# A fused layer of three token mixers: another deal of the weight stream's units, and score steps in two halves

**Profiler page.** How to read it: one execution, slowest core, us unless ns; L and a number is a source line. 1 busy time by engine, 2 the same in 40 slices (tenths; PEclk the granted TensorE clock), 3 DMA queues, 4 the chain that set the end, 5 groups by cost and what they waited for, 6 DMA issues and landing times.

```text
span 664.5 us, 9756 instructions; the slowest of 8 cores (661.2 to 664.5 us)
## 1 busy us (share of the span) xinstructions
PE 593.9 (89%) x4080; PEld 347.9 (52%) x4080; DVE 170.5 (26%) x328; ACT 152.9 (23%) x326; POOL 20.1 (3%) x23
## 2 busy tenths in 40 slices
PE   4589989999999986999999999999988889996674
PEld 2135567756556653644566556666655556851121
DVE  2211333232221246321591314000123232021002
ACT  1112354323232320312111211111344412200010
POOL 1000200000000000000000000000000000000000
PEclk9989999999999999799999999999999999999999
DMA  8999996969999999699999999999999999999994
GB/s 255 341 342 334 348 333 223 305 204 327 347 342 346 344 308 319 224 306 323 344 337 344 343 314 331 333 339 343 326 316 334 333 299 334 321 296 345 343 349 153
DMA packets 29565, 210.12 MB, mean 316 GB/s; under 512 B 3409, under 2 KB 3537, under 8 KB 4305
## 3 DMA queue, kind: packets, MB, share of 16 engines
q1 hardware_dynamic: 29522, 209.50, 94.5%
HBM read 208.96 MB, written 0.52 MB: 315 GB/s over the span
## 4 chain that ended last, share of the span: by engine, by line
PE 64%; DMA 23%; DVE 6%; ACT 5%; issue 1%; SPq 0%; DVEq 0%; ACTq 0%
PE ps L894 24%; DMA raw<-stream 23%; PE ps L1030 7%; PE ps L911 6%; PE ps L1009 5%; PE ps L1010 4%; PE ps L1011 4%; PE ps L965 3%; PE ps L966 2%; PE ps L967 2%; PE ps L925 2%; ACT sq_scrap L692 2%; DVE tr L1316 1%; ACT tr L743 1%; PE ps L939 1%
## 5 line engine op out<-in xcount | busy, mean ns | idle before, releaser
L894 PE MATMUL ps<-raw,own 128*64 128x512 f32 x832 | 201.8, 613 | 15.6 <-DMA raw<-stream 13.2
L894 PEld LDWEIGHTS ps<-raw,own 128*64 128x64 f32 x832 | 54.2, 139 | 108.1 <-issue 81.5
L1316 DVE SCALAR_TENSOR_TENSOR tr<-ps,nw,tr 128x512 fp32r<-128x512 f32 (+1 forms) x48 | 31.6, 659 | 147.3 <-ACT tr L743 147.3
L761 ACT ACTIVATE ut<-ps,nw 128x512 f32<-128x512 f32 (+1 forms) x48 | 29.6, 616 | 146.6 <-PE ps L1011 146.6
L911 PEld LDWEIGHTS ps<-raw,q 128*64 128x64 f32 x768 | 43.6, 138 | 33.1 <-issue 29.7
L911 PE MATMUL ps<-raw,q 128*64 128x128 f32 x768 | 52.6, 279 | 6.8 <-DVE tr L1316 5.6
L965 PE MATMUL ps<-tile,tr 128*128 128x256 f32 (+3 forms) x160 | 55.8, 349 | 0.0
L1009 PE MATMUL ps<-pt_hi,xh 128*128 128x256 f32 (+3 forms) x160 | 53.3, 333 | 0.7 <-DVE mark L1408 0.7
L1030 PE MATMUL ps<-raw,ut 128*64 128x128 f32 x768 | 52.3, 279 | 0.0
L966 PE MATMUL ps<-tile,tr 128*128 128x256 f32 (+3 forms) x160 | 50.7, 317 | 0.0
L967 PE MATMUL ps<-tile,tr 128*128 128x256 f32 (+3 forms) x160 | 50.6, 316 | 0.0
(11 more groups left out here) (175 smaller groups left out, 486.6 us busy)
## 6 DMA issues: line engine op xcount, KB each, us to landing
raw<-stream SPq DMA_DIRECT2D x197, 1024.0 KB, 10.4
raw<-stream SPq DMA_DIRECT2D x2, 512.0 KB, 15.9
ik_raw<-ikw SPq DMA_DIRECT2D x1, 640.0 KB, 22.7
x_again<-own_rows SPq DMA_DIRECT2D x1, 512.0 KB, 3.3
out<-o_rows SPq DMA_DIRECT2D x2, 256.0 KB, 2.0
cst<-consts SPq DMA_DIRECT2D x1, 130.0 KB, 4.3
nw<-norms SPq DMA_DIRECT2D x1, 20.0 KB, 3.3
post_row<-post_w SPq DMA_DIRECT2D x1, 8.0 KB
```

The costliest lines, as they stand in the source:

```text
L761: nc.scalar.activation(dst, src, ACT.Copy, scale=nw[:, col:col + 1]).then_inc(u_ready, 1)
L894: ins = mm(ps[T * par:T * par + T, GROUP_BANKS[p], :], rows[:, k, :], w[:, GC * par:GC * par + GC], start=k == 0, stop=k == units_of(name) ...
L1316: V.scalar_tensor_tensor(out=lo, in0=ps[:, KEYS, 0:columns(m)], scalar=nw[:, col:col + 1], in1=hi.bitcast(F32), op0=ALU.mult, op1=ALU.subt ...
```

**Timings so far.**

- time, median of the runs: 667.63 us (lowest 667.09)
- profiled execution: 666.27 us, span of its slowest core 664.5 us
- spans of the eight cores: 661.2 to 664.5 us, mean granted clock 0.983 to 0.990
- TensorE (PE): 593.9 us busy, 89% of the span
- VectorE (DVE), ScalarE (ACT), GpSimd (POOL): 170.5, 152.9 and 20.1 us busy
- read from HBM: 208.96 MB, 315 GB/s over the span
- the stream's queue: 94.5% of the 16 engines' span

**Computes.**

```python
h = rms_norm(x, pre_norm_w)
z = h @ w_in            # rq rk rv rg | aq ak av ag | iq ik iw | mq mg | three branch gates
y_ret = silu(rg) * head_group_norm(retention(rq, rk * 128**-0.5, rv), ret_gn_w)
y_dsa = silu(ag) * dsa_attention(aq, ak, av, iq, ik, iw * 16**-0.5, top_k=128)   # indexer picks keys
y_mem = silu(mg) * memory_cross_attention(mq, mem, mem_norm_w, w_mem_kv)         # 256 memory tokens
merged = sigmoid(g_ret) * (y_ret @ w_up_ret) + sigmoid(g_dsa) * (y_dsa @ w_up_dsa) \
       + sigmoid(g_mem) * (y_mem @ w_up_mem)
out = x + rms_norm(merged @ w_o, post_norm_w)
```

**Patch.**

- The account in `make_schedule` now follows more: when bank MISC, the turned keys, the tiles and the group banks come free, and when a pair can land at the earliest. `even_schedule` takes the backlog from 2.0 to 11.75 whose account ends first. More fillers are the least behind a key step of retention and sparse attention (2 for 1).
- A score step comes in two halves, before and behind the transposes of the next keys. For mem both stand ahead of them, behind a filler.
- The second token tile of a pair is turned a key step later. An empty place follows the item `ik 7`, and `idx 0` comes after the retention weights.
- mem's key steps use banks KEYS and KEYS + 1 in turn.
- The last retention scores that share a bank with sparse scores are copied out by ScalarE; the second half of the next sparse score step waits for the copy.
- The group `aq` goes to the second group bank.

```diff
--- before.py
+++ after.py
...
-COST = {"T": 0.55, "S": 2.05, "U": 2.1, "turn": 0.5, "PT": 0.5, "xt": 0.5, "mt": 0.5, "spread": 0.4, "ik": 0.95,
-        "idx": 0.5, "spare": 0.4, "score": 1.0, "iw": 1.0, "iw2": 0.3, "key": 1.05, "val": 0.95}
-MEMORY_COST = {"T": 0.35, "S": 0.8, "U": 0.85}
-PROJECTION_COST, LANDING = 0.91, 1.555
+COST = {"T": 0.53, "S": 1.2, "S2": 0.9, "U": 2.15, "turn": 0.55, "PT": 0.55, "xt": 0.55, "mt": 0.55, "spread": 0.5, "ik": 1.0,
+        "idx": 0.55, "spare": 0.4, "score": 1.1, "iw": 1.0, "iw2": 0.3, "key": 0.97, "val": 0.93}
+MEMORY_COST = {"T": 0.3, "S": 0.45, "S2": 0.4, "U": 0.9}
+READING = {"xt": 2.1, "mt": 2.1, "PT": 2.1, "ik": 1.2, "idx": 1.1, "turn": 1.3, "spread": 2.0, "spare": 1.3, "iw": 0.6,
+           "iw2": 0.6, "score": 2.0}
+PROJECTION_COST, UNIT_US, FIRST_LANDED, SHORTEST_FETCH = 0.875, 1.55, 10.7, 7.0
+COPIED, SPLIT_UP, GROUP_READ = 1.1, 2.0, 1.3
 MEM_FILLS, KEPT_BACK = 7, 4
...
     later = []
     clock, pe, turned = 0, 0.0, 0
-    landed, used = [6.0], []
+    landed, used, unit_at = [], [], {}
+    second = None
+    kz_at = tr_at = tiles_at = misc_at = 0.0
+    group_at = [0.0, 0.0]
     def emit(*item):
-        nonlocal pe
+        nonlocal pe, kz_at, tr_at, tiles_at, misc_at
         items.append(item)
-        in_memory = item[0] in MEMORY_COST and item[1] >= 32
-        if item[0] != "unit":
-            pe += (MEMORY_COST if in_memory else COST).get(item[0], 0)
-        if item[0] == "turn":
+        kind = item[0]
+        cost = (MEMORY_COST if kind in MEMORY_COST and item[1] >= 32 else COST).get(kind, 0)
+        if kind != "unit" and cost:
+            if kind in IN_ORDER:
+                pe = max(pe, misc_at)
+            if kind in ("xt", "mt"):
+                pe = max(pe, landed[unit_at["x" if kind == "xt" else "m", item[1] // 2]])
+            elif kind == "T":
+                pe = max(pe, kz_at)
+            elif kind == "S":
+                pe = max(pe, tr_at, tiles_at)
+            pe += cost
+            if kind in IN_ORDER:
+                misc_at = pe + READING[kind]
+            if kind in ("xt", "mt"):
+                if item[1] % 2 == 0:
+                    tiles_at = misc_at
+                used[unit_at["x" if kind == "xt" else "m", item[1] // 2]] = pe
+            elif kind == "T":
+                tr_at = pe + SPLIT_UP
+        if kind == "turn":
             items.append(("post", item[1]))
-        elif item[0] in IN_ORDER:
+        elif kind in IN_ORDER:
             items.append(("read", item))
     def after(delay, *item):
         later.append((clock + delay, item))
     def unit(*what):
-        nonlocal clock, pe
-        free = used[len(units) - 2 * PAIRS] if len(units) >= 2 * PAIRS else 0
-        landed.append(max(landed[-1], free) + LANDING)
+        nonlocal clock, pe, kz_at
+        u = len(units)
+        if u % 2:
+            landed.append(landed[-1])
+        elif u < 2 * PAIRS:
+            landed.append(FIRST_LANDED + UNIT_US * u)
+        else:
+            free = max(used[u - 2 * PAIRS], used[u - 2 * PAIRS + 1])
+            landed.append(max(landed[-1] + 2 * UNIT_US, free + SHORTEST_FETCH))
         if what[0] in KEPT:
-            used.append(max(landed[-1], pe) + 4)
+            unit_at[what] = u
+            used.append(pe)
         else:
+            if what[0] == "key" and what[1] != M:
+                pe = max(pe, tr_at)
+            elif what[0] not in ("key", "val") and what[2] == 0:
+                if second or what[0] == "aq":
+                    group_at.reverse()
+                pe = max(pe, group_at[0])
             pe = max(pe, landed[-1]) + COST.get(what[0], PROJECTION_COST)
             used.append(pe)
+            if what[0] == "key":
+                kz_at = pe + COPIED
+            elif what[0] != "val":
+                group_at[0] = pe + GROUP_READ
         emit("unit", len(units))
...
     reserve = MEM_FILLS + KEPT_BACK
-    waiting = deque([("ik", 7), ("idx", 0), ("PT", R, 0), ("PT", R, 1), ("PT", R, 2)] +
-                    [("idx", n) for n in range(1, 8)] + [("score",)])
+    waiting = deque([("ik", 7), None, ("PT", R, 0), ("PT", R, 1), ("PT", R, 2)] +
+                    [("idx", n) for n in range(8)] + [("score",)])
     def one_waiting():
-        if waiting:
-            emit(*waiting.popleft())
-
-    def key_step(n, kept=None, turns=()):
+        it = waiting.popleft() if waiting else None
+        if it:
+            emit(*it)
+
+    def key_step(n, kept=None, turn=None):
         unit("key", *KSTEPS[n])
         emit("keys out", n)
         if kept is not None:
             unit(*kept)
-        if n not in (0, 2 * KT):
+        if n >= 2 * KT:
+            catch_up(1, reserve)
+            if n > 2 * KT:
+                emit("S", n - 1)
+                emit("S2", n - 1)
+            emit("T", n)
+            emit("tsplit", n)
+            if turn:
+                emit(*turn)
+            return
+        if n:
             emit("S", n - 1)
         else:
             fill(1)
-        for it in turns[:1]:
-            emit(*it)
         emit("T", n)
         emit("tsplit", n)
+        if n:
+            emit("S2", n - 1)
+            if KSTEPS[n - 1] == (R, KT - 1):
+                emit("shared bank")
+        if turn:
+            emit(*turn)
     def last_key_step(n):
         catch_up(2, 0, False)
         emit("S", n)
+        emit("S2", n)
...
     fill(TURN_AFTER + 1)
     for t in range(KT + LAG):
+        fresh = t % 2 == 0 and 0 < t < KT
         if t < KT:
-            fresh = t % 2 == 0 and t > 0
-            key_step(KSTEP_AT[R, t], ("x", t // 2) if fresh else None, (("xt", t),) if fresh else ())
+            key_step(KSTEP_AT[R, t], ("x", t // 2) if fresh else None, ("xt", t) if fresh else None)
             if t == 15:
...
             elif t == 1:
                 emit("iw2")
-            catch_up(4 if t < LAG else 3 if t == LAG else 1, reserve, False)
-            if fresh:
-                emit("xt", t + 1)
+            catch_up(4 if t < LAG else 3 if t == LAG else 2, reserve, False)
+        if fresh and t < LAG:
+            emit("xt", t + 1)
         if t >= LAG:
-            key_step(KSTEP_AT[A, t - LAG])
+            key_step(KSTEP_AT[A, t - LAG], None, ("xt", t + 1) if fresh and t < KT else None)
         if t == 4:
...
             one_waiting()
         if t >= LAG:
-            catch_up(1, reserve, False)
+            catch_up(2, reserve, False)
         if t > 15:
             one_waiting()
     last_key_step(2 * KT - 1)
-    second = None
     for s in range(32):
...
     for a in range(KT):
         kept = a in (3, 7, 11)
-        key_step(2 * KT + a, ("m", (a + 1) // 4) if kept else None, (("mt", (a + 1) // 2),) if kept else ())
+        turn = ("mt", (a + 1) // 2) if kept else ("mt", a // 2 + 1) if a in (4, 8, 12) else None
+        key_step(2 * KT + a, ("m", (a + 1) // 4) if kept else None, turn)
         if a == 12:
             emit("factors", 0)
             after(2, "spread", 0)
-        catch_up(1, reserve)
-        if kept:
-            emit("mt", (a + 1) // 2 + 1)
     last_key_step(3 * KT - 1)
...
     flush()
     emit("total")
-    return (items, units, jobs, second), left
+    return (items, units, jobs, second), max(pe, landed[-1])
 def even_schedule():
-    for n in range(80):
-        schedule, left = make_schedule(0.25 * n)
-        if left > KEPT_BACK:
-            return make_schedule(0.25 * max(n - 1, 0))[0]
-    return schedule
+    return min((make_schedule(0.25 * n) for n in range(8, 48)), key=lambda made: made[1])[0]
...
 for _group in GROUPS:
     _new = next(u for u, w in enumerate(UNITS) if w[:2] == _group) >= SECOND
-    GROUP_BANKS.append(GROUP_B if _new and GROUP_BANKS[-1] == GROUP_A else GROUP_A)
+    GROUP_BANKS.append(GROUP_B if _group[0] == "aq" or _new and GROUP_BANKS[-1] == GROUP_A else GROUP_A)
...
         def columns(m):
             return 4 * T if m == M else 8 * T
+
+        def keys_bank(n):
+            return KEYS + (n % 2 if n >= 2 * KT else 0)
...
                 nc.scalar.activation(pt_hi[m][:, GC * r:GC * r + n], ps[:, MISC, 0:n],
                                      ACT.Copy).then_inc(pt_hi_done, 1)
+
+            def last_retention_keys_out():
+
+                act.wait_ge(s_done, KSTEP_AT[R, KT - 1] + 1)
+                nc.scalar.activation(rmem[:, :], scores[:, SEG[1]:SPAN], ACT.Copy).then_inc(bank_read, 1)
...
                 elif kind == "decay":
                     decays()
+                elif kind == "shared bank":
+                    last_retention_keys_out()
                 elif kind == "exps":
...
                     if group_before(p) is not None:
                         bank_taken(GROUPS[group_before(p)])
-                    elif p:
+                    if GROUP_BANKS[p] == GROUP_B and name != "aq":
                         pe.wait_ge(s_read, 2)
...
                         pe.wait_ge(u_ready, 32)
-                at_least(pe, t_lo, KSTEP_AT[m, a])
```

(51 more changed lines are left out.)

**After the run.** The edit saved 2.4% of the run time.

The kernel takes 651.03 us (median; 649.47 to 652.43) where the kernel before takes 667.36 us in the same comparison. The ratio is 0.9757, 95% interval 0.9728 to 0.9785: 16.3 us, or 2.4%, faster. One execution of the kernel before, of 741.87 us, is left out of the ratio. The profiled execution took 650.84 us, its slowest core 649.0 us.

What follows compares the result with a forecast made beforehand. The kernel was taken to end when the weight stream's own work plus idle time is over. Of 21.6 us idle in three stretches about 14 us were to go: 667.6 - 14 gives 654 us, between 645 and 662 us.

Steps and rivals of the forecast that it cites:

- TensorE holds the buffers in all three stretches, so the stream gains only what TensorE stops losing: Three stretches with 21.6 us of stream idle time, one from 100 to 160 us: TensorE holds the buffers and limits the gain.
- The waits: TensorE's waits: 6.6 us token bank, 5.6 us key bank, 6.4 us indexer's keys, some 4 us clock; three quarters of about 22 counted.
- the step without a waiting item: Behind the indexer's keys: a step with no waiting item now follows them and takes away TensorE's 6.4 us wait.
- those 4 us: Behind the wait for the indexer's keys: a lower clock over about 8 us costs some 4 us more, to be saved.
- The 14 us of stream time: Stream idle time expected to go: nearly all of 7.2 us, half to two thirds of 10.8 us, part of 3.6 us.
- Some of it comes back where both are full: Later, where stream and TensorE are both full: fillers spent early are missing, so some gain is lost; no size given.
- Half a score step hides the split of the keys: Key bank: half a score step and the fillers stand between turn and next key unit, taking away a 5.6 us wait.
- Where mem has a second bank: mem's key steps: a second key bank helps take away the key bank's wait, 5.6 us in all.
- The way to slower, fillers spent too soon,: Value steps behind the early fillers: TensorE alone sets the pace, stream idles over 21.6 us, about 673 us; slower: chance 0.06.

**Why the prediction was right, and which of its steps missed.**

654 us was forecast, 645 to 662; 651.03 us was measured.

**The main cause.** The kernel's time is that of the weight stream, 210 MB at about 345 GB/s, plus what the stream falls short while TensorE holds the buffers. Between 60 and 600 us that shortfall went from 41.6 to 25.8 us in the traces of the two slowest cores. Two things did it together. TensorE's waits for other engines fell from 25.8 to 12.9 us, and fillers (units of plain projections, gates and up projections) are dealt earlier between the score steps. With the new steps and the old order of units, the median core of the die whose cores all kept their clock took 654.5 us, against 663.5 us before and 646.8 us after; with the new order of units and the old steps the kernel gained 2.6 us; with both, 16.3 us.

**"TensorE holds the buffers in all three stretches, so the stream gains only what TensorE stops losing": wrong of the first stretch.** From 100 to 160 us TensorE lost only 1.9 us (58.11 us busy of 60), while the stream ran at 258 GB/s. What was wrong there was the mix: a score step occupies TensorE for about 2 us and uses no unit, a filler uses one in about 0.9 us. The new order of units alone, in the old kernel, brought 324 GB/s, while TensorE was busy for 58.70 us. With the new steps and the old order it stayed at 249 GB/s. But dealing fillers earlier leaves fewer for later: with the new order in the old kernel the stream ran at 314 GB/s from 160 to 240 us (342 before) and at 269 GB/s from 240 to 300 us (285 before). Only with the new steps as well did most of the gain stay (329 and 306 GB/s).

**The waits, forecast at 22 us with the clock, three quarters of it (some 16.5 us) to be kept: too large.** By the rows of waits 12.9 us went. The token bank's wait went from 6.6 us to no row, the key bank's from 5.6 to 1.0 us. The indexer's keys were over-estimated: the step without a waiting item gave back 3.2 of 6.4 us, as the retention weights that now come next need the same bank, which VectorE frees only when the keys are ready (it worked from 242.64 to 254.41 us without a pause, the first half of that on the retention weights). The clock was low again behind the rest on the slowest core, 5.32 us for 12 matmuls that take 2.79 us at the other level, so those 4 us were not saved there. They were saved on cores 4 and 5, where the same matmuls took 2.79 us behind the same wait, but these were not the cores that set the time. The Trainium skill, "TensorE: Matmul & The Clock Gate", section "HAM oscillation — how this bites in real kernels", describes waits in which TensorE falls back to the lower clock and starts the next matmuls cold; the row of before (1.98 us for 16 matmuls that took 1.09 us later) and that of core 0 after agree, those of cores 4 and 5 after do not. The item's new place counts nevertheless: with the first index score put back right behind the indexer's keys, the wait is 6.6 us and the kernel 0.7% slower.

**The 14 us of stream time, by stretch.** From 240 to 300 us 7.2 us of idle share were to go nearly whole; 4.8 us are left (share 0.92). From 100 to 160 us half to two thirds of 10.8 us were to go; all but 0.6 us went. From 480 to 600 us a part of 3.6 us was to go; all went. The first error and the other two nearly cancel, so that 654 us lies within 3 us of the measured time is in part luck. By share, the idle time outside the first and last stretch fell by only some 10 us (21.6 to 11.4 us), while the time fell by 16.3 us: the share was the wrong measure, and the term was too small. At share 0.82 the stream moved 258 GB/s, 75% of 345, and at 0.97 it moved 318 GB/s, 92%. In GB/s the shortfall of the stages fell by 15.8 us, and the spans differ by 15.5 us. The Trainium skill, "Perfetto Trace Analysis", section "Identifying the Most-Contended Engine", advises HBM utilization instead of occupancy for DMA; this trace agrees.

**"Some of it comes back where both are full": right, from 160 to 240 us.** There 3.0 us came back, and the rate fell on every core (341 to 342 GB/s before, 326 to 329 after). The 2.0 us from 60 to 100 us and the 1.6 us from 300 to 480 us in the traces of the slowest cores lie within what the cores of one kernel differ by (309 to 341 and 332 to 336 GB/s).

**"Half a score step hides the split of the keys": not what mattered.** With both halves joined the wait grew from 1.0 to 2.5 us and the kernel took 651.72 us, no different within its interval. That the fillers behind the step hide it was not tried. **"Where mem has a second bank"** was part of a change that did matter: with mem's key steps as before the kernel was 0.6% slower (the intervals just overlap), and the rate from 480 to 600 us fell from 338 to 317 GB/s.

**The way to slower, fillers spent too soon,** was real, but smaller than the earlier gain: the new order of units in the old kernel still ended 2.6 us faster than before, not 5 us slower.

**What to carry to other kernels.**

- Where a stream and TensorE are both near full, read the stream stage by stage in GB/s. A stage can starve the stream with TensorE 97% busy; what it lacks there is work that frees buffers quickly.
- Spreading such work better and taking out waits pay together. Either alone moved its loss to another stage, or left one uncured: 2.6 and 9 us alone, 16.3 us together.
- When a job is moved away from a long wait on a shared bank, look at what comes next on the same bank. It inherits the wait.

**What the runs showed that was not expected.**

The kernel with the new steps and the old order of units had a third level of the granted clock on two cores of its profiled execution, from about 140 to nearly 300 us: 0.81. In all four of its executions two to four cores had a mean clock of 0.940 to 0.954, not always the same ones. Core 1 of the profiled one:

```profile
160.00:240.00 80.00, 80.00 (x474) 50.14 (x472) 16.26 (x21) 23.50 (x53) 3.60 (x3) 0.81 0.93 314
```

Core 2 did 526 matmuls there in 75.5 us, core 1 474 in 80 us; it ended 17.3 us later. The kernel differs from the faster one only in where fillers stand. And with the old steps and two fillers at least behind a key step, one execution of five took 684.09 us, with a mean clock of 0.935 on two cores of the other die. What sets the clock off is open. The Trainium skill, "TensorE: Matmul & The Clock Gate", section "Seeing it yourself", tells of a current limiter that takes a whole die to 13/16 (81.2%) of the clock. The level agrees with 0.81; that it takes the whole die does not, as cores 2 and 3 of the same die had 1.00 from 160 to 240 us.
